# Six unused products on TensorE taken out of a three-layer transformer kernel

**Trace summary.** How to read it: one execution, slowest core, us unless ns; L and a number is a source line. 1 busy time by engine, 2 the same in 40 slices (tenths; PEclk the granted TensorE clock), 3 DMA queues, 4 the chain that set the end, 5 groups by cost and what they waited for, 6 DMA issues and landing times.

```text
span 1108.9 us, 16809 instructions
## 1 busy us (share of the span) xinstructions
PE 1073.8 (97%) x6832; PEld 953.2 (86%) x6832; DVE 708.4 (64%) x897; ACT 503.5 (45%) x627; POOL 31.2 (3%) x47
## 2 busy tenths in 40 slices
PE   6999999999999999999999999999999999999997
PEld 6999898788888879989788888888999878888886
DVE  5768575368676445597667776446477667777642
ACT  5646465354444335655444444335522246443431
POOL 0100010000000001000000000000000000000000
PEclk9999999999999999999999999999999999999999
DMA  8833544245555546433145455554543144545521
GB/s 319 331 114 115 190 171 153 76 171 190 189 189 191 190 152 250 152 118 117 56 167 199 181 197 182 195 189 169 188 138 114 54 152 152 208 173 197 193 101 38
DMA packets 26714, 183.51 MB, mean 165 GB/s; under 512 B 3008, under 2 KB 3152, under 8 KB 5408
## 3 DMA queue, kind: packets, MB, share of 16 engines
q1 hardware_dynamic: 24912, 175.47, 44.3%
q0 software_dynamic: 1744, 7.20, 1.8%
HBM read 181.61 MB, written 1.05 MB: 165 GB/s over the span
## 4 chain that ended last, share of the span: by engine, by line
PE 89%; DVE 6%; ACT 2%; issue 1%; POOL 1%; DMA 1%; POOLq 0%; SPq 0%; DVEq 0%
PE GT L1569 12%; PE D L1569 10%; PE GT L1530 9%; PE GT L1532 9%; PE GT L1531 9%; PE D L1532 7%; PE D L1530 7%; PE D L1531 7%; PE GT L1572 5%; PE D L1572 4%; PE D L2081 2%; PE D L1625 1%; DVE s_wlo L859 1%; PE GT L1568 1%; POOL s_rstd L372 1%
## 5 line engine op out<-in xcount | busy, mean ns | idle before, releaser
L859 DVE TENSOR_TENSOR s_wlo<-s_raw,s_whi 128x2048 fp32r<-128x2048 f32 (+1 forms) x165 | 374.9, 2277 | 249.9 <-ACT s_whi L444 249.7
L444 ACT ACTIVATE s_whi<-s_raw 128x2048 fp32r<-128x2048 f32 (+1 forms) x165 | 312.8, 1904 | 161.2 <-PE D L1532 96.9
L1569 PE MATMUL GT<-s_x,s_whi 128*128 128x512 f32 x576 | 199.0, 394 | 1.8 <-DVE s_x L888 1.8
L1569 PE MATMUL D<-s_x,s_whi 128*128 128x512 f32 x480 | 165.6, 393 | 0.0
L1572 PE MATMUL GT<-s_x,s_wlo 128*128 128x256 f32 x504 | 141.8, 281 | 0.0
L1569 PEld LDWEIGHTS GT<-s_x,s_whi 128*128 128x128 f32 x576 | 104.5, 188 | 20.6 <-issue 2.3
L1572 PE MATMUL D<-s_x,s_wlo 128*128 128x256 f32 x420 | 118.1, 281 | 0.0
L1530 PE MATMUL GT<-s_x,s_whi 128*128 128x256 f32 (+1 forms) x392 | 112.1, 286 | 1.2 <-DVE s_x L888 1.2
L1532 PE MATMUL GT<-s_x,s_wlo 128*128 128x256 f32 (+1 forms) x392 | 109.8, 280 | 0.0
L1531 PE MATMUL GT<-s_x,s_whi 128*128 128x256 f32 (+1 forms) x392 | 109.4, 279 | 0.0
L1530 PE MATMUL GT<-s_whi,s_x 128*128 128x256 f32 (+1 forms) x344 | 106.9, 311 | 2.1 <-DVE s_x L1464 1.1
(11 more groups left out here) (322 smaller groups left out, 1644.2 us busy)
## 6 DMA issues: line engine op xcount, KB each, us to landing
s_raw<-in_stream SPq DMA_DIRECT2D x165, 1024.0 KB, 4.8
s_gb<-in_rows POOLq DMA_DIRECT2D x4, 512.0 KB, 4.2
s_xn<-in_x SPq DMA_DIRECT2D x2, 512.0 KB, 4.0
s_y<-in_mem POOLq DMA_DIRECT2D x1, 1024.0 KB, 11.3
s_w<-in_cmpw POOLq DMA_DIRECT2D x1, 1024.0 KB, 8.1
out<-s_y SPq DMA_DIRECT2D x4, 256.0 KB, 2.0
s_poolm<-in_poolm POOLq DMA_DIRECT2D x1, 768.0 KB, 14.6
s_retd<-in_retm POOLq DMA_DIRECT2D x1, 768.0 KB, 5.3
```

What stands on the lines that cost most here:

```text
L444: nc.scalar.activation(whi[:, u % RING, 0:n], raw[:, u % RING, 0:n], ACT.Copy)\
L859: nc.vector.tensor_tensor(wlo[:, u % RING, 0:n], raw[:, u % RING, 0:n], whi[:, u % RING, 0:n], ALU.subtract).then_inc(lo_ready, 1)
L1569: ins = nc.tensor.matmul(o[:, f, :], hi[:, kt, c], x2[:, kt, :], start=kt == 0, stop=kt == KT - 1)
```

**Old kernel.**

- time, median of 3 runs: 1110.28 us (1110.19 to 1110.34)
- profiled execution: time, span: 1110.75 us, 1108.9 us
- granted TensorE clock, mean: 0.999
- TensorE (PE) busy: 1073.8 us, 97%
- VectorE (DVE) busy: 708.4 us, 64%
- ScalarE (ACT) busy: 503.5 us, 45%
- chain that ended last: PE 89%, DVE 6%, ACT 2%
- records of line 1612 (the unused products): 12, of 590 to 595 ns

**Reference program.**

```python
def first_block(x, mem, ...):
    ...
    x = x + rmsnorm(xo @ w_xo, g_x_post)
    hf = rmsnorm(x, g_ffn_pre)                               # norm 3
    ff = (jax.nn.silu(hf @ w_gate) * (hf @ w_up)) @ w_down
    x = x + rmsnorm(ff, g_ffn_post)
    return x

def second_block(x, ...):
    for layer in range(2):
        h = rmsnorm_2(x, norm_mix_g[layer])                  # norm 4 (layer 0), norm 6 (layer 1)
        mix = retention_nsa_mixer(h, ...) if layer == 0 else hgrn2_mixer(h, ...)
        x = x + mix
        h = rmsnorm_2(x, norm_ffn_g[layer])                  # norm 5, norm 7
        x = x + (jax.nn.silu(h @ w1) * (h @ w3)) @ w2
    return rmsnorm_2(x, final_norm_g)

def hgrn2_mixer(h, ...):
    ...
    o = hgrn2_chunkwise(heads(q), heads(k), heads(ip), heads(log_f))
    o = o * lax.rsqrt(jnp.mean(o * o, axis=-1, keepdims=True) + EPS) * norm_g
    return (transposed(o) * jax.nn.sigmoid(gp)) @ w_out
```

**Modification.** The two products ahead of norm 3, the two ahead of norm 4 and the two behind the recurrence's outputs are removed, and with them the helper that issues them. No wait, signal, tile or other product is touched.

```diff
-            def keep_clock(bank_, times):
-
-                for _ in range(times):
-                    nc.tensor.matmul(bank_[:], ident, cst[:, 0:512], start=True, stop=True)
-
             def norm_transposes(n, src=None):
 
                 src = xn if src is None else src
                 o = norm_banks(n)
-                if 3 <= n <= 4:
-
-                    keep_clock(o[3], 2)
                 for t in range(NT):
                     pe.wait_ge(sem("diag_ready"), 2 * n + t + 1)
                     for kt in range(KT):
...
                 ins.then_inc(sem("hg_out"), 1)
 
-            keep_clock(TB[0], 2)
             for j in range(4):
                 if j < 2:
 
```

**After the run.** Run time stayed within half a per cent, up by 0.31%.

| | before | after |
|---|---|---|
| time, median of 7 runs each | 1110.34 us (1110.09 to 1111.34) | 1114.22 us (1111.42 to 1115.07) |
| profiled execution: time, span | 1110.75 us, 1108.9 us | 1112.57 us, 1110.8 us |
| granted TensorE clock, mean | 0.999 | 0.996 in the profiled run, 0.990 to 0.995 in the six others |
| TensorE busy | 1073.8 us | 1069.5 us |
| VectorE, ScalarE busy | 708.4, 503.5 us | 708.5, 503.8 us |

The kernel became slower: ratio 1.0031, 95% interval 1.002 to 1.0042, some 3.9 us. TensorE is busy 4.3 us less and the other engines as long as before. The runs spread over 3.6 us, where those of before spread over 1.3 us, and the profiled run is one of the shorter ones.

A forecast was written before the change was run, and what follows sets the result against it. At the norms and behind the recurrence TensorE was taken to wait for VectorE, whose chain sets the restart. Direct gain 0 and a holding clock summed to 0, giving 1110.5 us, between 1109.8 and 1115.0.

The forecast's parts named there:

- likeliest case: At both norms and behind the recurrence, the clock holds through the longer pauses; sum 0, kernel 1110.5 us.
- the removed products were off the path: At the norms and behind the recurrence, nothing waits for the 3 x 1.88 = 5.64 us of dummies; direct gain 0.
- that the clock would hold: Pauses of at most 3.6 us at each norm and 2.2 us behind the recurrence are shorter than some 5 us.
- the price of a fall at a norm: 32 records take 0.230 instead of 0.128 us each: 6.5 us for both norms, 2 to 3 us for one partly hidden.
- price of one slow record: A transposing product at low clock takes 0.230 us, read from the kernel's start, against 0.128 us at the second norm.
- the way to the slower side: The clock falls at both norms, adding 6.5 us, kernel 1116.8 us; slower by over 0.2% had chance 0.40.

**Why the prediction was wrong in its likeliest case.**

**The cause.** The change made the kernel 3.9 us slower (1114.22 against 1110.34 us) because TensorE's granted clock now falls from 1.00 to 0.50, from 2.4 to 1.2 GHz, in the lengthened pauses or just behind them, and the real products that follow run at the lower clock until it comes back. In the trace of the changed kernel that happened at norm 4, where 32 transposing records ran on for 5.42 us, and behind the recurrence, where records with 512 columns took 0.63 us instead of 0.39. With all six products kept at their places but cut to 8 columns, so that the instructions were the same and only their work was gone, the kernel took 1114.3 us, where the kernel before, measured beside it, took 1111.56 us, and the clock fell at all three places. Over all five traces with pauses left open, or filled with tiny products, the clock fell in 9 of 10; in the 8 pauses with the full products, those of the kernel before included, it fell in none.

**Right: the removed products were off the path.** The prediction put the direct gain of 5.64 us less TensorE work at 0. TensorE restarted at norm 3 at 222.10 us instead of 222.09, still set by VectorE's diagonal, and behind the recurrence 2.40 us after the start of the last real product in both traces (884.94 to 887.34, before 884.61 to 887.01).

**Wrong: that the clock would hold.** The prediction took from the end of the trace before, where the clock fell some 5 us after the last product, that a pause of 3.6 us at the norms is probably, and one of 2.2 us behind the recurrence clearly, too short. One fall was read as a limit. In the changed kernel's own trace the clock fell 3.8 us after the last product at the end; with the products behind the recurrence put back alone, it fell at norm 3 some 2.4 us after the last product (218.7 to 221.1). The same pause of 3.40 us at norm 3 left the clock alone in one trace and lowered it in another. Behind the recurrence the pause of 2.01 us (1.83 us behind the tiny products), 1.09 us of transposes and a second pause of 1.13 us were enough in two traces; in a third, with only the recurrence's products left out, the fall came already during the transposes, and there the loss was the largest. The prediction had looked at the first of these pauses only.

The Trainium skill, in "TensorE: Matmul & The Clock Gate", section "Part 1: The HAM clock gate", tells of two states of the clock gate, half and full rate, and calls the number of slow products at a kernel's start variable from run to run, since the chip's watch on activity runs freely and isn't reset when a kernel starts. The traces agree with both observations, while no run shows the reason: outside of slices that hold a change only 0.50 and 1.00 are seen, and the first 5 us of products held 22 records in one trace and 29 in another.

**Wrong in size: the price of a fall at a norm.** The prediction had 32 x 0.102 = 3.3 us each, 2 to 3 us with some of it hidden, and 6.5 us for both. Measured from the restart to the first product of the next unit, in the traces with a fall, and behind the recurrence from the first transposes to the second ones:

| | clock held | with a fall | a fall costs |
|---|---|---|---|
| norm 3 | 5.20 us | 5.92 and 6.57 us | 0.72 and 1.37 us |
| norm 4 | 5.20 us | 5.92 to 6.57 us (four traces) | 0.72 to 1.37 us |
| behind the recurrence | 7.87 us | 9.40 to 10.21 us (three traces) | 1.53 to 2.34 us |

The prediction's price of one slow record, 0.230 us, was right: with the norms' products left out 8 of them took 0.234 us each at a clock of 0.50. What it missed is how few pay it, and how much is covered. The clock is back before the norm's last products: in the changed kernel's trace 15 of the 32 records at norm 4 ran at 0.50, in the longest falls (6.57 us) 27 and 28. The wait of 0.51 us for the second tile's diagonal takes up part of the slow work, and in those longest falls the wait of 0.59 us for the split tile as well. Behind the recurrence the transposes are only 1.09 us and are followed, after one wait of 0.71 to 1.13 us, by wide products that wait for nothing more, so the slow stretch falls on work that sets the end. There the prediction had no price at all.

**The sum.** With only the norms left open the kernel was 1.2 us above the kernel before as measured beside it, with only the recurrence left open 2.0 us; together 3.2 us, within the interval of the whole change (1.002 to 1.0042 of 1110.34 us, 2.2 to 4.7 us). In the profiled run of the changed kernel the two falls cost 0.82 + 1.53 = 2.35 us, and the span grew by 1.9 us: between norm 4 and the recurrence this run was 0.53 us faster than the trace before (466.20 against 466.73 us), without a difference in the clock. The six other runs had a mean granted clock of 0.990 to 0.995; they were not traced, so how many falls each had, and where, is open. An estimate from the mean and the span, (1 - mean) x span / 0.5, gives them 11 to 22 us at 0.50, against some 9 us in the profiled run (both with the low clock at the end of the span), and the two runs at 0.990 are among the three longest.

The runs without a trace point the same way where the clock hardly fell. With only the recurrence left open ten of eleven runs had a mean clock of 0.996 to 0.997 and took 1112.34 to 1114.66 us; the one at 0.998 took 1110.95 us, no more than the kernel before beside it (1111.56 us, all runs at 0.998 or 0.999). But the clock doesn't set all of the spread: at the same mean of 0.996 that kernel's runs lie up to 2.3 us apart, and the cause of that is open.

The time lay within the range given (1109.8 to 1115.0 us) because the fall had been named as the way to the slower side; the likeliest case, 1110.5 us, did not come about. That it lay within the range was in part luck: a fall at a norm was priced too high and one behind the recurrence at nothing, and the two misses offset each other.

**What to carry to other kernels.**

Work without use on an engine that waits can pay if it holds a clock that the work behind the wait needs: judge it by what runs after the pause, at either clock, and not by the path that it lies off. Add up a chain of pauses with little work between them, and don't take a limit for the clock from one fall in one trace: the same pause went both ways. To tell "the instruction is needed" from "its work is needed", keep the instruction and shrink its work.

**What was not expected of the hardware.**

Behind the recurrence pauses of only 1.8 to 2.0 us and of 0.7 to 1.1 us, with 1.09 to 1.55 us of transposes between them, went with a fall in three of three traces, in one of them before the second pause; of the five 3.40 us pauses at the norms one left the clock at 1.00.

The kernel before was itself 1.2 us slower beside the four experiments than beside the change (1111.56 against 1110.34 us), and products of 256 columns ran at two paces at a granted clock of 1.00. Groups of TensorE between 766 and 805 us, first of the kernel with only norm 4 left open, then of the one with only the recurrence left open:

```profile
L1530 PE MATMUL GT<-s_x,s_whi 128*128 128x256 f32 x109 | 31.0, 284 | 0.0
L1531 PE MATMUL GT<-s_x,s_whi 128*128 128x256 f32 x109 | 30.7, 282 | 0.0
```

```profile
L1530 PE MATMUL GT<-s_x,s_whi 128*128 128x256 f32 x106 | 29.6, 280 | 0.0
L1531 PE MATMUL GT<-s_x,s_whi 128*128 128x256 f32 x106 | 29.4, 277 | 0.0
```

Their mean is 4 to 5 ns apart, and the four other traces have the shorter one here. What sets the pace was not tried; such drift is of the size of the smallest differences above, which is why the run with norm 4 alone stays inconclusive in its time.
